# Issuing the P times V sums of the attention one slot later

### What is the reference?

```python
logits = einsum('bqhd,bkhd->bhqk', q[:, s0:e], k[:, :e]) * scale     # 8 heads of 64
logits = logits + c_bh[:, :, s0:e, None] - c_bh[:, :, None, :e]      # cumulated log forget gates
logits = where(qpos[:, None] >= arange(e)[None, :], logits, -inf)
p = softmax(logits, axis=-1)
outs.append(einsum('bhqk,bkhd->bqhd', p, v[:, :e]))
...
y_a = y_a @ w_a
merged = sigmoid(g_a) * y_a + sigmoid(g_b) * y_b
x = x + merged @ w_o
x = x + square(relu(rmsnorm(x) @ w_up)) @ w_down
```

### What was edited?

The P times V sums of group k-1 now stand in slot k, right behind the scores of group k+1 and ahead of the filler quarter; before, the sums of group k stood at the end of slot k. The last group's sums stand between the two last whole fillers (74 and 75), which follow the loop. The transposition of a head comes one slot later, and VectorE's order follows: it normalizes a finished head in the next slot, ahead of the eviction of a filler.

```diff
         if groups[k][7] and groups[k][2] == 1:
-            turn_at[k + 3] = 4 * groups[k][0] + groups[k][1]
+            turn_at[k + 4] = 4 * groups[k][0] + groups[k][1]
...
             for k in range(G):
                 if k + 1 < G:
                     scores(k + 1)
+                if k >= 1:
+                    weighted(k - 1)
                 if k in quarter_at:
                     u, qr = quarter_at[k]
                     filler(u, [qr])
-                weighted(k)
                 if k in turn_at:
                     turn(turn_at[k])
...
             filler(74, range(4))
+            weighted(G - 1)
             filler(75, range(4))
-            w.wait_ge(a_e, G)
             w.wait_ge(v_uv, 16)
             yb_unit(1, Wb[0], 0)
             turn(15)
...
             for k in range(G):
+                if k - 1 in ylast:
+                    w.wait_ge(p_pv, k)
+                    normalize(ylast[k - 1])
                 u, qr = quarter_at.get(k, (NPROJ, 0))
                 if u < NPROJ and qr == 3:
                     evict_filler(u)
-                if k in ylast:
-                    w.wait_ge(p_pv, k + 1)
-                    normalize(ylast[k])
                 if k in turn_at:
                     take_turn(turn_at[k])
+            w.wait_ge(p_pv, G)
+            normalize(31)
             take_turn(15)
```

### Where does the old version spend its time?

How to read it: one execution, slowest core, us unless ns; L and a number is a source line. 1 busy time by engine, 2 the same in 40 slices (tenths; PEclk the granted TensorE clock), 3 DMA queues, 4 the chain that set the end, 5 groups by cost and what they waited for, 6 DMA issues and landing times.

```text
span 1252.9 us, 22628 instructions; the slowest of 8 cores (1241.8 to 1252.9 us)
## 1 busy us (share of the span) xinstructions
PE 1150.8 (92%) x8332; PEld 589.7 (47%) x8332; DVE 487.3 (39%) x765; ACT 559.7 (45%) x733; POOL 237.1 (19%) x238
## 2 busy tenths in 40 slices
PE   4798876999999998887999999999999999999994
PEld 2354434666666664443444444444444444444441
DVE  1256763333334331004222246543344334434456
ACT  3577624887887887870222234211111111111253
POOL 1301214000000000003222200423323332333220
PEclk9799978999999999998999999999999999999997
DMA  9943003001001000008122182303123030312024
GB/s 232 235 135 102 1 11 58 2 2 32 2 2 32 3 11 17 2 8 170 26 38 38 16 186 82 62 1 67 27 41 68 1 68 1 67 18 50 1 86 183
DMA packets 20377, 68.47 MB, mean 55 GB/s; under 512 B 3440, under 2 KB 4304, under 8 KB 15552
## 3 DMA queue, kind: packets, MB, share of 16 engines
q0 software_dynamic: 6736, 31.58, 15.6%
q1 hardware_dynamic: 13248, 35.43, 9.1%
q10 hardware_dynamic: 288, 0.03, 0.0%
HBM read 89.62 MB, written 8.98 MB: 79 GB/s over the span
## 4 chain that ended last, share of the span: by engine, by line
PE 82%; ACT 5%; DVE 4%; DMA 4%; issue 3%; POOL 1%; ACTq 0%; DVEq 0%; POOLq 0%; SPq 0%
PE pss L614 18%; PE pss L631 18%; PE pss L448 8%; PE pss L334 6%; PE pss L468 6%; PE pss L331 5%; PE pss L562 3%; PE pss L598 3%; PE pss L567 3%; ACT PT L737 2%; PE pss L527 2%; PE pss L522 2%; DVE hown L806 2%; PE pss L350 2%; PE pss L494 1%
## 5 line engine op out<-in xcount | busy, mean ns | idle before, releaser
L1006 DVE TENSOR_TENSOR x1T<-pss,x1T 128x512 f32<-128x512 f32 x256 | 176.1, 690 | 249.3 <-PE pss L631 222.5
L737 ACT ACTIVATE PT<-pss 128x1024 bf16<-128x1024 f32 x224 | 226.5, 1024 | 51.7 <-PE pss L448 30.2
L631 PE MATMUL pss<-aT,fdn 128*128 128x512 bf16 x1024 | 227.0, 379 | 0.8 <-DVE x1T L1006 0.8
L614 PE MATMUL pss<-h2T,fup 128*128 128x512 bf16 x1024 | 226.2, 379 | 1.1 <-DVE x1T L993 1.1
L780 ACT ACTIVATE rl<-pss 128x512 f32<-128x512 f32 x128 | 76.3, 597 | 334.4 <-PE pss L614 333.0
L1094 POOL TENSOR_TENSOR aT<-rl 128x512 bf16<-128x512 f32 x128 | 133.9, 1047 | 260.5 <-ACT rl L780 260.5
L631 PEld LDWEIGHTS pss<-aT,fdn 128*128 128x128 bf16 x1024 | 100.3, 98 | 122.3 <-issue 2.4
L614 PEld LDWEIGHTS pss<-h2T,fup 128*128 128x128 bf16 x1024 | 100.1, 98 | 122.1 <-issue 1.6
L468 PEld LDWEIGHTS pss<-V,PT 128*128 128x128 bf16 x2176 | 100.5, 98 | 83.7 <-issue 66.3
L468 PE MATMUL pss<-V,PT 128*128 128x65 bf16 x2176 | 118.8, 194 | 16.4 <-ACT PT L737 9.5
L334 PE MATMUL pss<-hown,Wp 128*128 128x512 bf16 x256 | 79.5, 394 | 13.4 <-DVE hown L806 8.8
(11 more groups left out here) (142 smaller groups left out, 1217.0 us busy)
## 6 DMA issues: line engine op xcount, KB each, us to landing
xbuf<-xown SPq DMA_DIRECT2D x8, 1024.0 KB, 8.9
xbuf<-xprev SPq DMA_DIRECT2D x8, 1024.0 KB, 9.5
xres<-xown SPq DMA_DIRECT2D x32, 256.0 KB, 5.0
fup<-w_up POOLq DMA_DIRECT2D x8, 1024.0 KB, 10.4
fdn<-w_down POOLq DMA_DIRECT2D x8, 1024.0 KB, 15.1
out<-ostg SPq DMA_DIRECT2D x32, 256.0 KB, 2.1
Wb<-wmrg POOLq DMA_DIRECT2D x8, 768.0 KB, 8.4
Wp<-wpair POOLq DMA_DIRECT2D x12, 256.0 KB, 10.9
```

The source lines that it names most:

```text
L614: ins = e.matmul(ps(fc), fup[e8 % 2][:, kc * 512 + fc * 128:kc * 512 + (fc + 1) * 128], h2T[:, kc * T + I * 512:kc * T + (I + 1) * 512], s ...
L631: ins = e.matmul(ps(4 + dc % 4), fdn[e8 % 2][:, fc * 1024 + dc * 128:fc * 1024 + (dc + 1) * 128], aT[n % 2][:, fc * 512:(fc + 1) * 512], s ...
L737: e.activation(out=PT[k % 3][:, :], in_=ps(sb, 2), func=AF.Exp, scale=0.125).then_inc(a_e, 1)
L1006: e.tensor_tensor(xsl(dc, I), ps(4 + dc % 4), xsl(dc, I), ALU.add).then_inc(v_dn, 1)
```

### What were the times without the change?

| what | value |
|---|---|
| time, median of 3 runs | 1254.31 us |
| the profiled execution: time / span of its slowest core | 1254.79 us / 1252.9 us |
| spans of the 8 cores | 1241.8 to 1252.9 us |
| TensorE matmul busy | 1150.8 us, 92% |
| ScalarE busy | 559.7 us, 45% |
| VectorE busy | 487.3 us, 39% |
| mean granted TensorE clock of the slowest core | 0.967 |
| P times V matmuls (L468) start between | 203.3 and 560.0 us |
| L468, 2176 matmuls: busy / idle just before them | 118.8 us / 16.4 us |

### What was predicted before the run?

The prediction took TensorE to bound the first three pairs, and TensorE and ScalarE to wait for each other in the last. Its sum was 1254.3 - 4 + 1.7 = 1252 us, with a range of 1246 to 1257.

### What happened to the run time?

Run time went down by 0.56%.

| what | before | after |
|---|---|---|
| median of 20 runs | 1254.84 us | 1246.47 us |
| ratio to before, 95% interval | | 0.9944 (0.9932 to 0.9956) |
| spans of the 8 cores in the profiled execution | 1241.8 to 1252.9 us | 1234.4 to 1245.6 us |

The ratio leaves out executions in which a die was disturbed, and so is not the ratio of the two medians. It stands for 7.0 us (0.0056 of 1254.84 us), with an interval of 5.5 to 8.5 us. The kernel became faster by 0.56%; the prediction was 1252 us, and the measured time lies 0.5 us above the lower end of its range, 1246 to 1257 us.

A forecast was written before the change was run, and what follows sets the result against it.

The forecast's parts named there:

- this mechanism: Last pair: once an exponential is done, scores come first and sums after, so ScalarE gets scores sooner; 3.5 to 4 us won.
- 4.9 us of ScalarE's waits for scores: Last pair: ScalarE's waits for scores, 15 times, taken as the bound on the gain.
- no gain from the first three pairs: First three pairs: TensorE, busy 249.26 of 252 us, bounds the kernel and work is unchanged, so nothing is gained.
- the 1.7 us delay of Wo is given back at the end: End: last sums behind filler 74 delay the Wo load, and the Wb load behind it holds the chain; 1.7 us lost.
- The wait ahead of the stash: Last pair: ScalarE's 6.9 us of waiting for a gate filler ahead of its stash stay, since the filler comes no sooner.

### Why was the prediction right in its direction and too small?

**The main cause, the last pair of heads.** The main cause of the gain is that, after the change, the next scores and not the sums follow an exponential on TensorE. In the last pair 24 of 80 slots have no filler, and ScalarE, with the exponentials and the 14 tanh of the stash, sets much of the pace. The scores of group k+2 need the banks that exponential k frees. Before, eight sums stood between the two (0.24 us from the first sum to the next scores), and ScalarE ran dry for about as long; the change is in effect a swap of these sums with the scores. Summed over the pair, ScalarE's idle time between two exponentials fell from 10.3 us (30 gaps over 0.1 us) to 5.9 us (12 gaps), and the pair from 98.48 to 93.57 us. With the new order in the last pair alone the kernel gained 4.1 us and its last pair took 93.98 us; with half of the sums put ahead of the scores, about half of the gain of the pair was lost, at the same granted clock (95.9 us); with the sums behind the filler as well, so that the scores still came first, the gain stayed and grew (90.7 us at the same clock). The prediction gave this mechanism and 3.5 to 4 us for it; it measured 4.9. It took 4.9 us of ScalarE's waits for scores as an upper bound, but that was the figure of one line of waits, from 478 us on. Over the whole pair the gaps between exponentials shrank by 4.4 us, and exponentials that find their scores ready start before the end of the one ahead of them (22 times before, 38 times after), which won another 1.0 us that no wait shows; the waits ahead of the tanh took 0.7 us back.

This kernel's order matters because each engine works its queue in order: the Trainium skill, "PSUM — Partial Sum Buffer", section "Engine vs sequencer instructions", says that the queue of ScalarE is strictly first in, first out, and that matmuls start and complete in program order. The stretches of the traces read here agree: after, the exponential behind a tanh that waited 0.40 us for its filler did not overtake it, and before, the scores that the same exponential had released as the sums ahead of them came 0.24 us behind these.

**The step that failed: "no gain from the first three pairs".** The prediction read TensorE's busy time of 249.26 in 252 us as "bound by TensorE, nothing to win". But the busy time of matmuls is modelled, with ends that reach over the start of the next one (two filler matmuls that start 0.216 us apart are drawn 0.38 us long), and hides short stalls. From start to start, the kernel before had nine stalls at the sums in pair 2, of 0.1 to 0.4 us and 2.2 us in all (core 5): after the short slots of the diagonal blocks, an exponential over 1024 columns (1.02 us) is not done when its sums come. The new order takes these away: pairs 2 and 3 lost 0.72 us each, and with the new order in the first three pairs alone the kernel gained 2.4 us (ratio 0.9981, 0.997 to 0.9991). It would have been more, but for a new wait which the prediction did not see either: the transposition one slot later falls behind the eviction of a filler on VectorE, and the first sums of the second head wait for the yaT copy, 1.14 us from start to start, once per pair. With the transposition one slot sooner this wait went, and the two pairs fell by 1.2 and 1.1 us more.

**The step that the median hides: "the 1.7 us delay of Wo is given back at the end".** The order is as the prediction said: the load of Wo is issued 1.02 us ahead of the products with Wb, 2.75 us before. In the median over the cores the stretch from these products to the matmul that waits for Wb did not grow (22.64 us, 22.57 before). But the cores part in two: after, four take 23.65 to 23.97 us and four 21.09 to 21.64 us, where all eight took 21.55 to 23.19 us before. The four late ones have the longest spans, and the metric is the slowest core: there the stretch grew from 23.02 to 23.93 us, and with the last sums put back ahead of the filler it was 22.44 us. So the term is 0.9 to 1.5 us where it counts, and 1.7 was near. The time does not show it: with the last sums put back, the ratio to before is 0.9942 (0.9925 to 0.9959), against 0.9944, and 1.5 us lie inside these intervals. The load of Wb is issued 9.7 us behind the first of the products in all three kernels; why it then lands late on half of the cores was not tried.

**What held.** The wait ahead of the stash did stay: ScalarE's idle time in front of the tanh was 6.9 us before and 7.6 after, since the gate filler comes no sooner. It fell, to 4.8 us, when the filler was moved ahead of the sums.

**The sum.** Forecast: 4 won, 1.7 given back, nothing elsewhere, 2.3 us. Measured: 4.9 in the last pair and 0.7 in each of the second and third pair, with 0.1 given back in the median and 0.9 on the slowest core, which is 6.2 or 5.4; the rest of the 7.0 us (5.5 to 8.5) was not separated, and lies in stretches that differ by more than that from core to core, such as the first pair (88.2 to 91.7 us after). The gain was three times the forecast; the time is inside the range because the range was wide, and by 0.5 us.

### What carries over to other kernels?

When a queue that works in order is released by another engine, put first what that engine needs next, and behind it what only this engine needs. A stretch in which an engine shows 99% busy can still hold stalls: measure from start to start, by kind of neighbour, before writing "no gain here". A median over cores can hide what the slowest core pays, and the time is that of the slowest core: look at its stretch too. And when work moves by a slot, follow the buffers that it frees: here one transposition a slot later fell behind another engine's longer job, and cost more than half of what the new order saved there.

### What was not expected of the hardware?

The granted clock of the last pair is not a fixed number but a count of drops. At its start ScalarE loads a table for the first tanh (1.28 us), and TensorE stands 2.26 us. Behind that stall, in the kernel after, matmuls of the scores came 427 ns apart in place of 215, which is half of the full clock (1.2 in place of 2.4 GHz):

```profile
470.52 1.28 ACT L726 ACT_TABLE_LOAD   x1 [0.64 <-PE pss L494]
...
473.05 0.59 PE L448 MATMUL pss<-QA,KA 86*128 86x512 bf16 x2 [2.26 <-ACT PT L740]
...
474.22 1.06 PE L448 MATMUL pss<-QA,KA 86*128 86x512 bf16 x2
```

The stall alone does not decide it. In the kernel with the filler ahead of the sums it is 2.01 us on every core, and the clock dropped on some cores and not on others, here on core 4 and then not on core 2 (stretch, length, busy time of TensorE's matmuls, its weight loads, VectorE, ScalarE and GpSimd, granted clock, DMA share, GB/s):

```profile
470.00:480.00 10.00, 9.41 (x91) 5.52 (x91) 1.69 (x5) 7.71 (x10) 0.00 (x0) 0.86 0.01 2
```

```profile
470.00:480.00 10.00, 9.36 (x105) 5.76 (x106) 1.91 (x5) 8.73 (x12) 0.00 (x0) 1.00 0.01 2
```

In the same 10 us core 2 did 105 matmuls and core 4 91. Over the last pair, that kernel's cores with a mean granted clock of 1.0 took 89.2 us and those with 0.981 took 90.7 us, a step of 1.5 us. The kernel with the earlier transposition shows the same steps: 92.3 us at 1.0, 94.0 at 0.982 and 95.4 at 0.964. Before, all eight cores stand at 0.983, and after, seven at 0.982 (the eighth took 95.1 us at 0.964), so that the 4.9 us between the medians of these two hold no such step.
